# Stick-breaking attention: the weighted sums of head pairs 0 to 4 issued right behind the scores of a later pair, one step further on

## The chip, the core and the metric

One core of one Trainium2 chip runs the whole trunk as one program. The metric is the device time of one execution in microseconds (us). The kernel is written engine by engine: TensorE (PE), VectorE (DVE), ScalarE (ACT), GpSimd (POOL) and SyncE (SP) each have an instruction stream of their own, and they wait for each other on semaphores.

## The reference

The input is 256 frames of 1024 channels. Two layers: the first mixes over time with a state-space layer, the second with stick-breaking attention; each has a SwiGLU block before and after the mixer, and a gated embedding at its end. The change is in the attention, 16 heads of 64 channels:

```python
def stick_breaking_mixer(h, w_qkv, w_o):
    bsz, seq_len, _ = h.shape
    qkv = (h @ w_qkv).reshape(bsz, seq_len, 3, SB_HEADS, SB_HEAD_DIM)
...
        z = jnp.einsum('bhqd,bhkd->bhqk', qb, kb).astype(jnp.float32) * scale
...
        strict = s_pos < t_pos
        log_keep = jnp.where(strict, jax.nn.log_sigmoid(-z), 0.0)
        later = lax.cumsum(log_keep, axis=3, reverse=True) - log_keep
        att = jnp.where(strict, jnp.exp(jax.nn.log_sigmoid(z) + later), 0.0)
        outs.append(jnp.einsum('bhqk,bhkd->bhqd', att.astype(vb.dtype), vb))
    o = jnp.concatenate(outs, axis=2).transpose(0, 2, 1, 3).reshape(bsz, seq_len, D_MODEL)
    return o @ w_o
```

## The kernel before, in words

Every float32 weight matrix is streamed from HBM in chunks of 128x1024. For each chunk SP loads `raw`, ACT rounds it to `w_hi` (`split`, L662), DVE takes the rest as `w_lo` (L1070), and PE forms each product in three matmuls of 256 columns (`products`: L1667 w_hi by the high operand, L1668 w_lo by the high operand, L1669 w_hi by the low operand). Chunks go round in three buffers. A chunk of the attention has 24 such matmuls on PE.

The attention stage first makes the values. Then a loop of 18 steps (`for s in range(STEPS)`, written out in each engine's stream) works on the heads while PE goes on with weight chunks. Steps 0 to 11 hold the chunks of keys and queries, steps 12 to 17 those of the output matrix. Two heads, 2j and 2j+1, make pair j. The work on a head h:

- **scores(j)** on PE, in an even step s = 2j: keys by queries for both heads of the pair, into a PSUM bank for each head (L1957, L1960; 64 rows of the array each). They wait for `bank_taken`, the signal that DVE has scaled keys and queries out of PSUM.
- **softplus_part(h)** on ACT in step h: `z_abs` (L986), `z_exp` (L988), `z_log` (L992); then **drop_of(h)** on DVE (L1578), which needs `z_log`, and the masks on POOL (L500) and on DVE (L1585, **mask_later_keys**).
- **rounded_drop(h)** on ACT (L976) and **low_drop(h)** on DVE (L1571): `drop` as a high and a low part, `drop_both`.
- **exponent(h)** on PE at the end of step h+1 (L1925, four matmuls): the sums over later keys, added to the scores in PSUM. It waits for low_drop(h).
- **weights_of(h)** on ACT in step h+2 (L982): `att`, the exponential. It waits for exponent(h).
- **weighted_sums(j)** on PE (L1941, L1944; 64 columns of the array each): `att` by the values, both heads of a pair, into `o_bank`. Then ACT copies `o_bank` to the high part of the output operand (L1015) and DVE takes the low part (L1610), which frees `o_bank` for the next pair.

Scores and sums stand at the middle of the step's chunk, behind its first 12 matmuls, by a hook called `middle(s)`: scores in even steps, sums in odd ones from step 3, so sums(j) in step 2j+3. In each step of the loop, ACT's order in an odd step is weights_of(s-2), softplus_part(s), rounded_drop(s-1), split, and then the copy of `o_bank`; in an even step it is rounded_drop(s-1), weights_of(s-2), split, softplus_part(s). DVE's order in an odd step is drop_of(s), low_drop(s-1), split, mask, low part of `o_bank`; in an even one a tile of keys or queries (`take_kq`, L1542 queries, L1545 keys), low_drop(s-1), split, drop_of(s), mask. Queries are taken in steps 4, 8 and 12, whose scores need them at once; keys in steps 2, 6 and 10, whose scores don't.

Of the kernel before, what the change touches and what calls it, by code (L numbers as in the profile page):

```python
# [14 lines left out]
F32 = mybir.dt.float32  # L15
F32R = mybir.dt.float32r
BF16 = mybir.dt.bfloat16
ALU = mybir.AluOpType
ACT = mybir.ActivationFunctionType
# [4 lines left out]
HALF = [0, 0, 1, 0, 1, 0, 1, 0, 1, 0]  # L24
# [37 lines left out]
def hybrid_trunk(nc, x, p, ffn1_norm, ffn1_w1, ffn1_w3, ffn1_w2, mix_norm, ffn2_norm, ffn2_w1, ffn2_w3, ffn2_w2,  # L62
# [4 lines left out]
    KD = D // P  # L67
# [5 lines left out]
    NH, DH = 16, 64  # L73
# [4 lines left out]
    TAU, NC = 4, T // 4  # L78
    QG = 8
    STEPS = NH + 2  # L80
    DEPTH = 3
    norms = [ffn1_norm, mix_norm, ffn2_norm, ple_norm]
    norm_of = {"ffn1": 0, "s5": 1, "attn": 1, "ffn2": 2, "ple": 3}
# [2 lines left out]
    with ExitStack() as ctx:  # L86
# [14 lines left out]
        def sem(name):  # L101
            return ctx.enter_context(nc.semaphore(name))
# [14 lines left out]
        op_hi, op_lo = op_both[:, :, :, 0, :], op_both[:, :, :, 1, :]  # L117
# [56 lines left out]
        HW = T + P  # L174
        z_abs, z_exp, z_log, drop, att = (sb(name, [P, DEPTH, HW], at=mixer + 12 * KD * T + 4 * DEPTH * HW * i)
                                           for i, name in enumerate(("z_abs", "z_exp", "z_log", "drop", "att")))

        drop_both = sb("drop_both", [P, DEPTH, 2, HW], F32R, at=mixer + 12 * KD * T + 20 * DEPTH * HW)

# [48 lines left out]
        exponent_done, att_done, o_done = sem("exponent_done"), sem("att_done"), sem("o_done")  # L228
# [5 lines left out]
        op_hi_done, op_lo_done = sem("op_hi_done"), sem("op_lo_done")  # L234
# [102 lines left out]
        o_bank = acc[2][:, 0, :]  # L337
# [131 lines left out]
        def _(pool):  # L469
# [24 lines left out]
            def attention():  # L494

                for h in range(NH):
                    pool.wait_ge(drop_done, h + 1)
                    for c in (0, T):
                        d = drop[:, h % DEPTH, c:c + P]
                        pool.affine_select(out=d, in_=d, compare_op=ALU.is_gt, fill=0.0, base=0,  # L500
# [149 lines left out]
        def _(act):  # L650
# [13 lines left out]
            def split(n, width=1024):  # L664
                if n < n_chunks:
                    split_hi(n, n % RING, n // RING + 1, width)
# [289 lines left out]
            def attention(st, nxt):  # L956
                n0, o_set = st.n0, st.u + 1
                split(n0 + 3)
                for half in range(2):
                    for n in range(4 + 4 * half, 7 + 4 * half):  # L960
                        split(n0 + n)
                    act.wait_ge(r_ready, st.v + 1)
                    act.wait_ge(pe_done, n0 + 4 * half + 4)
                    for tb in range(TB):
                        act.activation(val[:, tb, 512 * half:512 * half + 512], val_bank[half][tb], ACT.Copy,
                                       scale=r_col[:, tb:tb + 1]).then_inc(bank_taken, 2)
                    split(n0 + 7 + 4 * half)
                act.preload_act_table_set("natural_log_exp_and_others")
                for n in (n0 + 12, n0 + 13):
                    split(n)  # L970

                def rounded_drop(h):
                    act.wait_ge(drop_masked, 2 * h + 2)
                    if h >= DEPTH:
                        act.wait_ge(exponent_done, h - DEPTH + 1)
                    act.activation(drop_both[:, h % DEPTH, 0], drop[:, h % DEPTH], ACT.Copy).then_inc(drop_hi_done, 1)  # L976

                def weights_of(h):
                    act.wait_ge(exponent_done, h + 1)
                    if h >= DEPTH:  # L980
                        act.wait_ge(o_done, h - DEPTH + 1)
                    act.activation(att[:, h % DEPTH], z_bank[h % Z_BANKS][:, 0:HW], ACT.Exp).then_inc(att_done, 1)  # L982

                def softplus_part(h):
                    act.wait_ge(z_done, h + 1)
                    act.activation(z_abs[:, h % DEPTH], z_bank[h % Z_BANKS][:, 0:HW], ACT.Abs).then_inc(abs_done, 1)  # L986
                    act.wait_ge(abs_done, h + 1)
                    act.activation(z_exp[:, h % DEPTH], z_abs[:, h % DEPTH], ACT.Exp, scale=-1.0).then_inc(exp_done, 1)  # L988
                    act.wait_ge(exp_done, h + 1)
                    if h >= DEPTH:  # L990
                        act.wait_ge(drop_done, h - DEPTH + 1)
                    act.activation(z_log[:, h % DEPTH], z_exp[:, h % DEPTH], ACT.Ln, bias=1.0).then_inc(log_done, 1)  # L992

                for s in range(STEPS):
                    if s % 2 == 0:
                        if s:
                            rounded_drop(s - 1)
                            weights_of(s - 2)
                        split(n0 + 14 + s)
                        if s < NH:  # L1000
                            softplus_part(s)
                    else:
                        if s > 1:
                            weights_of(s - 2)
                        if s == NH - 1:
                            rounded_drop(s - 1)
                        if s < NH:
                            softplus_part(s)
                            if s < NH - 1:
                                rounded_drop(s - 1)  # L1010
                            split(n0 + 14 + s)
                        if s >= 3:
                            j = (s - 3) // 2
                            act.wait_ge(o_done, 2 * j + 2)
                            act.activation(op_hi[:, HALF[o_set], j, :], o_bank, ACT.Copy).then_inc(op_hi_done, 1)  # L1015
                for j in range(NB - 2):
                    split(n0 + 31 + j)
                    prep(nxt.v, nxt.u, [j])
                split(n0 + 33)
                high_parts(nxt.v, nxt.u, 2)  # L1020
                high_parts(nxt.v, nxt.u, 3)
                square(nxt.v, 2)
                square(nxt.v, 3)
                split(n0 + 34)
# [42 lines left out]
        def _(dve):  # L1067
# [467 lines left out]
            def attention(st, nxt):  # L1535
                n0, o_set = st.n0, st.u + 1
# [50 lines left out]

                for s in range(STEPS):
                    if s % 2 == 0:
                        if 2 <= s <= 12:  # L1590
                            take_kq((s - 1) // 4 + 1, (s - 1) // 2 % 2)
                        if s:
                            low_drop(s - 1)
                        split(n0 + 14 + s)
                        if s < NH:
                            drop_of(s)
                            mask_later_keys(s)
                    else:
                        if s == NH - 1:
                            low_drop(s - 1)  # L1600
                        if s < NH:
                            drop_of(s)
                            if s < NH - 1:
                                low_drop(s - 1)
                            split(n0 + 14 + s)
                            mask_later_keys(s)
                        if s >= 3:
                            j = (s - 3) // 2
                            dve.wait_ge(op_hi_done, KD * o_set + j + 1)
                            dve.tensor_tensor(op_lo[:, HALF[o_set], j, :], o_bank, op_hi[:, HALF[o_set], j, :].bitcast(F32),  # L1610
                                              ALU.subtract).then_inc(op_lo_done, 1)
                for j in range(2):
                    dve.wait_ge(pe_done, n0 + 29 + j)
                    take_out(j)
# [50 lines left out]
        def _(pe):  # L1665
# [266 lines left out]
            def weighted_sums(j):  # L1932

                pe.wait_ge(att_done, 2 * j + 2)
                if j:
                    pe.wait_ge(op_lo_done, KD * o_set[0] + j)
                for first in (True, False):
                    for h in (2 * j, 2 * j + 1):
                        oh = o_bank[DH * (h % 2):DH * (h % 2) + DH, :]
                        if first:  # L1940
                            pe.matmul(oh, val[:, 0, h * DH:(h + 1) * DH], att[:, h % DEPTH, 0:T], start=True, stop=True,  # L1941
                                      skip_group_check=True)
                        else:
                            mm = pe.matmul(oh[:, P:T], val[:, 1, h * DH:(h + 1) * DH], att[:, h % DEPTH, T:HW], start=False,  # L1944
                                           stop=True, skip_group_check=True)
                mm.then_inc(o_done, 2)
# [17 lines left out]
            def middle(s):  # L1964
                if s % 2 == 0:
                    scores(s // 2)
                elif s >= 3:
                    weighted_sums((s - 3) // 2)

            o_set = [0]  # L1970

            def attention(st):
# [32 lines left out]

                for s in range(STEPS):
                    if s < 12:
# [258 lines left out]
```

## Time and profile before

| | us |
|---|---|
| median of 3 runs | 1065.75 (1064.26 to 1066.25) |
| the profiled execution's own time | 1065.61 |
| its span | 1063.9 |
| PE busy | 1046.9 (98%) |
| PE weight loads busy | 958.0 (90%) |
| DVE busy | 770.1 (72%) |
| ACT busy | 609.0 (57%) |
| POOL busy | 183.8 (17%) |

The span is what the trace covers, from the first instruction to the last; the execution's own time has 1.7 us around it. Busy time of PE counts overlapping matmuls as they are modelled, so 98% doesn't tell that nothing waits: waits of a few tenths of a microsecond show in the times at which matmuls start. The granted TensorE clock is 0.997 of full speed over the span, and the attention loop runs from about 755 to 831 us.

### The profile page before, as it was taken

How to read it: one execution, taken by the hardware profiler on the slowest of the kernel's cores; microseconds unless marked ns; L12 is line 12 of the kernel's file. 1: busy time of each engine (PE TensorE's matmuls, PEld its weight loads, DVE VectorE, ACT ScalarE, POOL GpSimd, SP SyncE). 2: the span in 40 equal slices, each digit the busy share in tenths (PEclk: the TensorE clock that was granted, in tenths of full speed). 3: DMA queues.
4: the chain of work that ended last, by engine and by line, in shares of the span. 5: the costliest groups of instructions: out<-in, count | busy, mean ns of one | idle time of the engine just before them, and what ended most of it. 6: DMA issues, size and time to landing. Idle time of an engine off the chain costs nothing.

```text
span 1063.9 us, 18870 instructions
## 1 busy us (share of the span) xinstructions
PE 1046.9 (98%) x7649; PEld 958.0 (90%) x7649; DVE 770.1 (72%) x943; ACT 609.0 (57%) x821; POOL 183.8 (17%) x196
## 2 busy tenths in 40 slices
PE   8999999999999999999999999999999999999997
PEld 8999999998898888888988888888999888888897
DVE  6778867899777767656887677566666777776566
ACT  6676655653265565544665555445677665655454
POOL 6999987300000000000000000000011000000000
PEclk9999999999999999999999999999999999999999
DMA  9765664531365656666556656666433566566652
GB/s 231 188 182 174 194 181 142 176 120 61 120 190 168 188 178 192 189 193 187 182 166 199 197 176 194 192 192 188 149 120 129 150 179 196 172 205 189 188 188 81
DMA packets 179679, 183.12 MB, mean 172 GB/s; under 512 B 16128, under 2 KB 173456, under 8 KB 179600
## 3 DMA queue, kind: packets, MB, share of 16 engines
q1 hardware_dynamic: 179456, 181.99, 56.8%
q8 instruction: 55, 0.90, 0.4%
q14 instruction: 24, 0.20, 0.1%
q10 hardware_dynamic: 144, 0.04, 0.0%
HBM read 180.95 MB, written 1.05 MB: 171 GB/s over the span
## 4 chain that ended last, share of the span: by engine, by line
PE 76%; DVE 9%; issue 5%; ACT 4%; POOL 3%; DMA 2%; SPq 0%; POOLq 0%; DVEq 0%; ACTq 0%
PE acc L2034 30%; PE acc L2036 15%; PE bank L1667 5%; PE bank L1668 5%; PE bank L1669 5%; DVE w_lo L1070 3%; PE acc L1667 3%; PE acc L1669 3%; PE acc L1668 3%; DMA raw<-in_ffn_w_dram 2%; ACT w_hi L662 2%; POOL tmp L512 2%; POOL small L512 1%; PE stat L1794 1%; POOL dense L580 1%
## 5 line engine op out<-in xcount | busy, mean ns | idle before, releaser
L1070 DVE TENSOR_TENSOR w_lo<-raw,w_hi 128x1024 fp32r<-128x1024 f32 x346 | 438.2, 1278 | 192.5 <-ACT w_hi L662 191.9
L662 ACT ACTIVATE w_hi<-raw 128x1024 fp32r<-128x1024 f32 x346 | 355.7, 1039 | 199.8 <-PE acc L2036 87.0
L2034 PE MATMUL acc<-op_both,w_hi 128*128 128x512 f32 x1056 | 368.8, 393 | 2.2 <-DVE w_lo L1070 1.4
L2036 PE MATMUL acc<-op_both,w_lo 128*128 128x256 f32 x1056 | 295.2, 280 | 0.0
L2034 PEld LDWEIGHTS acc<-op_both,w_hi 128*128 128x128 f32 x1056 | 198.2, 188 | 47.9 <-issue 4.2
L2036 PEld LDWEIGHTS acc<-op_both,w_lo 128*128 128x128 f32 x1056 | 198.3, 188 | 0.1
L2034 PE MATMUL acc<-g_all,w_hi 128*128 128x512 f32 x528 | 183.3, 392 | 0.1
L1667 PE MATMUL bank<-op_both,w_hi 128*128 128x256 f32 x584 | 168.7, 289 | 1.9 <-DVE op_both L1083 1.1
L1668 PE MATMUL bank<-op_both,w_lo 128*128 128x256 f32 x584 | 163.7, 280 | 0.0
L1669 PE MATMUL bank<-op_both,w_hi 128*128 128x256 f32 x584 | 163.7, 280 | 0.0
L2036 PE MATMUL acc<-g_all,w_lo 128*128 128x256 f32 x528 | 147.6, 280 | 0.0
L482 POOL TENSOR_TENSOR r_col<-mean_sq,minus_half 128x2 f32<-128x2 f32 x9 | 6.3, 695 | 763.4 <-DVE mean_sq L1107 763.4
L2034 PEld LDWEIGHTS acc<-g_all,w_hi 128*128 128x128 f32 x528 | 99.1, 188 | 22.3 <-issue 0.4
L1667 PEld LDWEIGHTS bank<-op_both,w_hi 128*128 128x128 f32 x584 | 110.0, 188 | 6.3 <-issue 3.7
L1668 PEld LDWEIGHTS bank<-op_both,w_lo 128*128 128x128 f32 x584 | 110.1, 188 | 0.1
L1669 PEld LDWEIGHTS bank<-op_both,w_hi 128*128 128x128 f32 x584 | 109.9, 188 | 0.0
L2036 PEld LDWEIGHTS acc<-g_all,w_lo 128*128 128x128 f32 x528 | 99.1, 188 | 0.0
L761 ACT ACTIVATE low_part<-acc 128x512 f32<-128x512 f32 x78 | 46.5, 596 | 54.0 <-PE acc L2036 54.0
L770 ACT ACTIVATE silu<-a_n 128x512 f32<-128x512 f32 x33 | 20.9, 632 | 55.1 <-DVE a_n L1257 55.1
L1667 PE MATMUL acc<-g_hi,w_hi 128*128 128x256 f32 x176 | 50.0, 284 | 0.1
L1669 PE MATMUL acc<-g_lo,w_hi 128*128 128x256 f32 x176 | 49.3, 280 | 0.0
L1668 PE MATMUL acc<-g_hi,w_lo 128*128 128x256 f32 x176 | 49.3, 280 | 0.0
(329 smaller groups left out, 1539.8 us busy)
## 6 DMA issues: line engine op xcount, KB each, us to landing
raw<-in_ffn_w_dram SPq DMA_DIRECT2D x258, 512.0 KB, 4.3
raw<-in_sb_w_qkv_dram SPq DMA_DIRECT2D x24, 512.0 KB, 3.6
raw<-in_s_w_glu_dram SPq DMA_DIRECT2D x16, 512.0 KB, 3.5
raw<-in_ple_gate_dram SPq DMA_DIRECT2D x16, 512.0 KB, 3.6
raw<-in_s_w_in_dram SPq DMA_DIRECT2D x8, 512.0 KB, 3.5
raw<-in_sb_w_o_dram SPq DMA_DIRECT2D x8, 512.0 KB, 3.5
raw<-in_ffn_w_dram SPq DMA_DIRECT2D x12, 256.0 KB, 3.3
raw<-in_ple_proj_dram SPq DMA_DIRECT2D x4, 512.0 KB, 3.6
```

Of the source, the lines that this page charges most:

```text
L512: link(pool.tensor_tensor(o, a, b, op))
L580: pool.tensor_tensor(o, xy[0], xy[1], op).then_inc(dense_ready, 1)
L662: act.activation(w_hi[:, slot, 0:width], raw[:, slot, 0:width], ACT.Copy).then_inc(hi_done, 1)
L761: act.activation(low_part[:, h], pairs[h][:, :, 1, :], ACT.Copy).then_inc(low_copied, 1)
L770: act.activation(silu[:, :, :], a_n[:, :, :], ACT.Silu).then_inc(silu_done, 1)
L1070: dve.tensor_tensor(w_lo[:, slot, 0:width], raw[:, slot, 0:width], w_hi[:, slot, 0:width].bitcast(F32), ALU.subtract).then_inc(lo_done, 1)
L1667: pe.matmul(o, wh, xh, start=start, stop=False, skip_group_check=True)
L1668: pe.matmul(o, wl, xh, start=False, stop=False, skip_group_check=True)
L1669: return pe.matmul(o, wh, xl, start=False, stop=stop, skip_group_check=True)
L1794: mm = pe.transpose(stat[:, P * q:P * q + P], w_in_state[:, second, 4 * i + q].rearrange("p t e h -> p (t e h)"), ident[:, :])
L2034: pe.matmul(pairs[h][:, m].rearrange("p i t -> p (i t)"), wh, x.rearrange("p i t -> p (i t)"), start=first, stop=False, skip_group_check=True)
L2036: return pe.matmul(pairs[h][:, m, 0, :], wl, x[:, 0, :], start=False, stop=last, skip_group_check=True)
```

## The change

A table `SUMS_AT` gives the step of each pair's weighted sums. Pairs 0 to 4 go to step 2j+4 (4, 6, 8, 10, 12), which is even, so that `middle(s)` issues scores(j+2) and right behind them sums(j). Pairs 5 to 7 stay at 2j+3 (13, 15, 17). Step 12 has sums(4) and step 13 sums(5). The copy of `o_bank` on ACT and its low part on DVE move with them: they stand at the end of the same even step, behind softplus_part and mask. Nothing is added or taken away, and no other wait is touched.

```diff
+    SUMS_AT = {2 * j + (4 if j < 5 else 3): j for j in range(NH // 2)}
...
                             split(n0 + 14 + s)
-                        if s >= 3:
-                            j = (s - 3) // 2
-                            act.wait_ge(o_done, 2 * j + 2)
-                            act.activation(op_hi[:, HALF[o_set], j, :], o_bank, ACT.Copy).then_inc(op_hi_done, 1)
+                    if s in SUMS_AT:
+                        j = SUMS_AT[s]
+                        act.wait_ge(o_done, 2 * j + 2)
+                        act.activation(op_hi[:, HALF[o_set], j, :], o_bank, ACT.Copy).then_inc(op_hi_done, 1)
...
-                        if s >= 3:
-                            j = (s - 3) // 2
-                            dve.wait_ge(op_hi_done, KD * o_set + j + 1)
-                            dve.tensor_tensor(op_lo[:, HALF[o_set], j, :], o_bank, op_hi[:, HALF[o_set], j, :].bitcast(F32),
-                                              ALU.subtract).then_inc(op_lo_done, 1)
+                    if s in SUMS_AT:
+                        j = SUMS_AT[s]
+                        dve.wait_ge(op_hi_done, KD * o_set + j + 1)
+                        dve.tensor_tensor(op_lo[:, HALF[o_set], j, :], o_bank, op_hi[:, HALF[o_set], j, :].bitcast(F32),
+                                          ALU.subtract).then_inc(op_lo_done, 1)
...
             def middle(s):
                 if s % 2 == 0:
                     scores(s // 2)
-                elif s >= 3:
-                    weighted_sums((s - 3) // 2)
+                if s in SUMS_AT:
+                    weighted_sums(SUMS_AT[s])
```

One line is added above all of these, so every line below it has a number one higher in the changed kernel (L1925 becomes L1926).

On PE, the middle of step 4. Before: scores(2) alone, between the two halves of the chunk:

```order
L1669 MATMUL bank<-op_both,w_hi 128x256
L1957 MATMUL misc<-qT,kT 128x256
L1957 MATMUL acc<-qT,kT 128x256
L1960 MATMUL misc<-qT,kT 128x128
L1960 MATMUL acc<-qT,kT 128x128
L1667 MATMUL bank<-op_both,w_hi 128x256
```

Now, at the same place:

```order
L1670 MATMUL bank<-op_both,w_hi 128x256
L1958 MATMUL misc<-qT,kT 128x256
L1958 MATMUL acc<-qT,kT 128x256
L1961 MATMUL misc<-qT,kT 128x128
L1961 MATMUL acc<-qT,kT 128x128
L1942 MATMUL acc<-att,val 64x256 x2
L1945 MATMUL acc<-att,val 64x128 x2
L1668 MATMUL bank<-op_both,w_hi 128x256
```

The four matmuls of sums(0) now stand between scores(2) and the second half of the chunk of step 4, ahead of exponent(3); the middle of step 3 is empty.

On ACT, steps 4 and 5 (`att` is weights_of, `z_abs` to `z_log` softplus_part, `drop_both` rounded_drop, `op_both` the copy of `o_bank`). Before, from the copy that ends step 3:

```order
L1015 ACTIVATE op_both<-acc 128x256
L976 ACTIVATE drop_both<-drop 128x384
L982 ACTIVATE att<-acc 128x384
L662 ACTIVATE w_hi<-raw 128x1024
L986 ACTIVATE z_abs<-misc 128x384
L988 ACTIVATE z_exp<-z_abs 128x384
L992 ACTIVATE z_log<-z_exp 128x384
L982 ACTIVATE att<-acc 128x384
L986 ACTIVATE z_abs<-acc 128x384
```

Now:

```order
L977 ACTIVATE drop_both<-drop 128x384
L983 ACTIVATE att<-acc 128x384
L663 ACTIVATE w_hi<-raw 128x1024
L987 ACTIVATE z_abs<-misc 128x384
L989 ACTIVATE z_exp<-z_abs 128x384
L993 ACTIVATE z_log<-z_exp 128x384
L1016 ACTIVATE op_both<-acc 128x256
L983 ACTIVATE att<-acc 128x384
L987 ACTIVATE z_abs<-acc 128x384
```

The copy moved from the end of the odd step to the end of the even one, between `z_log` and the `att` that opens the odd step. DVE's low part moved in the same way, from ahead of `take_kq` to behind the mask of the even step.

## Rows read from the trace of the kernel before

**Rows 1.** The page, busy time by engine.
```profile
PE 1046.9 (98%) x7649; PEld 958.0 (90%) x7649; DVE 770.1 (72%) x943; ACT 609.0 (57%) x821; POOL 183.8 (17%) x196
```

**Rows 2.** One line's instructions (L1957), who ended its engine's idle time: us, times.
```profile
  DVE qT L1542: 0.9, 3
```

**Rows 3.** PE in order of time, steps 3 and 4: start, length, line, out<-in.
```profile
765.29 0.34 PE L1925 MATMUL acc<-drop_both,minus_tri 128*128 128x384 f32 x1
765.47 0.22 PE L1925 MATMUL acc<-drop_both,minus_ones 128*128 128x128 f32 x1
...
767.16 0.28 PE L1669 MATMUL bank<-op_both,w_hi 128*128 128x256 f32 x1
767.37 0.65 PE L1941 MATMUL acc<-att,val 128*64 128x256 f32 x4
...
768.17 0.39 PE L1667 MATMUL bank<-op_both,w_hi 128*128 128x256 f32 x1
768.39 0.28 PE L1668 MATMUL bank<-op_both,w_lo 128*128 128x256 f32 x1
...
769.70 0.34 PE L1925 MATMUL acc<-drop_both,minus_tri 128*128 128x384 f32 x1
...
771.56 0.28 PE L1669 MATMUL bank<-op_both,w_hi 128*128 128x256 f32 x1
771.94 0.48 PE L1957 MATMUL misc<-qT,kT 64*128 64x256 f32 x1
...
772.59 0.27 PE L1960 MATMUL acc<-qT,kT 64*128 64x128 f32 x1
772.79 0.39 PE L1667 MATMUL bank<-op_both,w_hi 128*128 128x256 f32 x1
773.02 0.28 PE L1668 MATMUL bank<-op_both,w_lo 128*128 128x256 f32 x1
...
774.31 0.34 PE L1925 MATMUL acc<-drop_both,minus_tri 128*128 128x384 f32 x1
```

**Rows 4.** ACT in order of time, step 3 and the start of step 5.
```profile
766.01 0.49 ACT L982 ACTIVATE att<-acc 128x384 f32<-128x384 f32 x1 [0.52 <-PE acc L1925]
...
767.90 0.51 ACT L976 ACTIVATE drop_both<-drop 128x384 fp32r<-128x384 f32 x1
...
769.27 0.36 ACT L1015 ACTIVATE op_both<-acc 128x256 fp32r<-128x256 f32 x1
...
775.03 0.49 ACT L982 ACTIVATE att<-acc 128x384 f32<-128x384 f32 x1 [0.52 <-PE acc L1925]
```

**Rows 5.** DVE in order of time, step 3 and the start of step 4.
```profile
768.50 0.55 DVE L1571 TENSOR_TENSOR drop_both<-drop,drop_both 128x384 fp32r<-128x384 f32 x1
769.39 1.23 DVE L1070 TENSOR_TENSOR w_lo<-raw,w_hi 128x1024 fp32r<-128x1024 f32 x1 [0.34 <-ACT w_hi L662]
770.54 0.43 DVE L1585 TENSOR_TENSOR acc<-acc,later_keys 128x256 f32<-128x256 f32 x1
770.87 0.41 DVE L1610 TENSOR_TENSOR op_both<-acc,op_both 128x256 fp32r<-128x256 f32 x1
771.20 0.68 DVE L1542 SCALAR_TENSOR_TENSOR qT<-bank,r_row 128x512 f32<-128x512 f32 x1
```

**Rows 6.** PE in order of time, the exponent that waits, at the loop's end.
```profile
825.83 0.45 PE L1925 MATMUL acc<-drop_both,minus_tri 128*128 128x384 f32 x1 [0.36 <-DVE drop_both L1571]
826.11 0.22 PE L1925 MATMUL acc<-drop_both,minus_ones 128*128 128x128 f32 x1
```

**Rows 7.** PE in order of time, state-space stage: column modes one behind the other.
```profile
222.85 1.08 PE L1862 MATMUL bank<-scratch,ident 128*32 128x128 f32 x32
223.75 0.41 PE L1880 MATMUL stat<-r_diag,ones 128*32 128x64 f32 x8
...
231.06 1.08 PE L1862 MATMUL bank<-scratch,ident 128*32 128x128 f32 x32
232.07 1.09 PE L1838 MATMUL stat<-within,u_steps 128*64 128x128 f32 x16
```

## The prediction

> **What bounds the kernel now.** The page comes first: PE is busy for 1046.9 of 1063.9 us [rows 1], so the kernel is as long as PE's stream, and a change that only reorders PE's work can bring what PE loses at the seams or between them, and no more. So I went to the order of time on PE in the attention loop [rows 3] and looked at starts, since lengths overlap. Inside a chunk one matmul starts about 0.117 us behind the last: 11 of them from 773.02 to 774.31. The detour for sums(0) takes 768.39 - 767.16 = 1.23 us from the last matmul ahead of it to the second behind it, where two steps of 0.117 would do: it costs 1.00 us. Of that 0.80 is the block (767.37 to 768.17), 0.09 the late start in front and 0.11 the slow first matmul behind. Scores cost as much: block 0.85 (771.94 to 772.79), 0.11 behind it.
>
> Next, who is late. PE waits in two places only. Scores of steps 4, 8 and 12 wait for the queries (0.9 us over three [rows 2], of which the plain change of block would take some). At 771.94 the scores start 0.38 behind the last matmul instead of 0.21, so 0.17 is lost each time; DVE's tile ends at 771.20 + 0.68 = 771.88 [rows 5], and 0.06 is the signal. The other is the last exponent, outside the change.
>
> The view that decides is the third: the slack of the waits that do not show. exponent(2) starts at 769.70 [rows 3]. Its low_drop(2) is done at 768.50 + 0.55 = 769.05 [rows 5], so it could start at 769.11: slack 0.59 us. I followed this back. low_drop(2) stands behind rounded_drop(2) (767.90 [rows 4]), that stands on ACT behind softplus_part(3), and that behind weights_of(1), which starts at 766.01 after an idle 0.52 for exponent(1), issued at 765.29. So there is a **ring** on ACT, DVE and PE: exponent of an odd head, `att`, softplus of the next odd head, rounded and low part of the even head, exponent of the even head. From exponent(1) to the moment at which exponent(2) could start it is 769.11 - 765.29 = 3.82 us: 0.72 to `att` (775.03 - 774.31 gives the same), 2.49 to the low part, 0.55 and 0.06. PE needs 4.41 for the same stretch (765.29 to 769.70), and the ring is hidden.
>
> **The change, part by part.**
>
> 1. Seams. Each pair's sums cost four changes of the array's form with the scores (full to row halves, back, full to column halves, back); now it is three, row halves straight to column halves. A change costs 0.09 in front and 0.11 in the first matmul, 0.20 together. What does the direct one cost? Its form (row halves to column halves) is nowhere in this trace. The bounds are 0, if the sums' weights slip in behind the scores (nothing in the rows excludes it), and 0.40, two full changes. The nearest rows are in the state-space stage [rows 7]: the same 32 matmuls take 0.90 when the next block has the same form (222.85 to 223.75), 1.01 when it has another (231.06 to 232.07), so a direct change costs 0.11 up to the next block's start. From the last score matmul (772.59) to the return at 772.79 it is 0.20, 0.11 of streaming and 0.09. I take the same for the direct one: sums start 0.20 behind the last score matmul, block 0.80. PE's work falls by 0.20 for each of five pairs: -1.0 us.
>
> 2. The ring, against this. From scores to the next exponent it is now 774.31 - 771.94 = 2.37; with the sums between it is 3.17. exponent(odd) therefore comes 0.80 later after the scores, and `att`, everything behind it on ACT and low_drop(even) with it, for ACT has nothing to do in that time but the copy of `o_bank` (0.36 [rows 4]), which fits into the idle 0.52 that grows to 1.3. PE in turn has an empty middle in the odd step: 4.41 - 1.00 = 3.41 from exponent(odd) to exponent(even). The ring still takes 3.82. So PE waits 0.41 in steps 3, 5, 7, 9 and 11: +2.05 us. Step 13 still has its own sums and does not wait.
>
> 3. Restart. An exponent that waited starts slowly: 0.28 to its second matmul (825.83 to 826.11 [rows 6]) where 0.18 is usual (765.29 to 765.47). That is 0.10 for a stall; it counts only in the steps whose next scores are not held by the queries, 5 and 9: +0.2. Below that, 0 if it drains into the next waits; above, 0.5.
>
> 4. The queries. DVE's low part of `o_bank` leaves its place ahead of the queries (770.87, 0.33 to the next start [rows 5]). From low_drop(2) to scores(2) it then takes 771.94 - 768.50 - 0.33 = 3.11 us. Since exponent(2) can start 0.61 after low_drop(2) starts, the queries allow scores 2.50 after that exponent. PE alone would be there after 2.07 (from 769.70 to the plain start at 771.77). So steps 4, 8 and 12 wait 0.43 for queries instead of 0.17: +0.26 each, +0.8 us. The cover that hid this chain was the sums in the odd step.
>
> 5. The copies. The low part of `o_bank` in the even step stands behind the mask while DVE waits for the next logarithm; sums(j+1) come two steps later, and sums(5) in step 13 over 1 us after it. Nothing. Loads on SP, the weight chunks' splits and POOL's masks keep their places and have a step or more in hand: nothing.
>
> Sum: -1.0 + 2.05 + 0.2 + 0.8 = **+2.0 us** against the profiled execution of 1065.61, which lies 0.14 below the median of 1065.75. From the median: **1067.8 us**. A measurement of this kernel tells about 0.2%, 2.1 us, from no change, so this forecast lies just within that line. It is all there by step 14, whose scores should start 2.0 later than before.
>
> **The rivals.**
>
> - *The direct change of form costs double* (chance 13%). Place: between the last score matmul and the first of the sums, five times. If the interval is 0.40 and not 0.20, each step's exponent and its ring are later by as much, since the ring is what ends last: +1.0 more, 1068.8. The point from which it counts as slower by over 0.2% is 0.23. For it: rows to columns is a bigger turn than columns to columns. Against: [rows 7] and the equal price of all changes in [rows 3].
> - *PE stays the only bound* (10%), the one on the other side. Place: ACT in the odd steps. If softplus of the odd head did not have to stand behind `att` there, or DVE took the low part sooner, the 0.59 of slack would not be used up, and only the gains were left: -1.0 from the seams and 3 x 0.17 for queries that no longer wait, together -1.5, 1064.2. It decides if the exponent of the even head starts within 3.41 of the odd one. For it: PE at 98% and ACT at 57% [rows 1]. Against: ACT's order, and the 0.72 from exponent to `att`, the same in both steps [rows 3, 4]. The Trainium skill's page TensorEngine Tiling (Array Packing), Key Properties, says that a change of tiling mode drains TensorE while a change of tile does not; by that rule alone, one drain fewer for each pair, the kernel becomes faster by about 1 us. The rows agree on the drain; they only put a longer chain beside it.
> - *The direct change is free* (7%): +1.0 instead of +2.0, 1066.8. For it: weights are fetched ahead of running matmuls inside a chunk. Against: in [rows 7] a change is never free. The page TensorE: Matmul & The Clock Gate, Part 2, has the weight load pulled ahead of running matmuls, which would give this result; no row shows it across a change of form.
>
> That the sums do not move where the text says is excluded by the instruction order shown ahead: exponent(3) stands behind them.
>
> **How the numbers follow.** The forecast has 70%. Its parts are good to some 0.5 us (restart 0 to 0.5; each of the eight waits is rounded at 0.02 or so), and medians of three runs scatter by some 0.7 us (the runs shown go from 1064.26 to 1066.25). Against the line of 2.1 us it gives slower by over 0.2% in a bit under half of its cases, the rest within. The first rival is slower nearly always; the second is within mostly and faster in a third; the third is within. Together: slower 0.43, same 0.53, faster 0.04. The range goes from 1065.0 (the free change with its scatter and part of the way to the second rival, the rest of which is left out) to 1069.4 (double change with scatter).
>
> **What would show it.** In the changed profile: (a) the sums' first matmul 0.20 behind the last score matmul in step 4, exponent(3) 3.17 behind the first score; (b) PE idle of about 0.4 before the exponents of heads 2, 4, 6, 8, 10, put down to DVE's low_drop (L1572), each time 3.82 behind the exponent before; (c) scores of steps 4, 8, 12 put down to the queries (L1543), with 2.50 from the exponent ahead; from one score to the next about 9.5 where queries are taken, about 9.2 where keys are; (d) ACT idle ahead of `att` in odd steps about 1 us, not 0.52; (e) everything ahead of step 3 unchanged, everything behind step 14 shifted by one amount. The forecast is wrong if (b) is missing: then the ring was not as read. It is wrong in size if the interval in (a) differs, 5 times its error.

## The result and the profile after

| | before | after |
|---|---|---|
| median of the runs | 1065.03 us (18 runs, 1063.9 to 1066.36) | 1067.72 us (18 runs, 1065.75 to 1069.84) |
| ratio | | 1.0024, 95% interval 1.0017 to 1.0031 |
| span of the profiled execution | 1063.9 us | 1066.6 us |
| loop, first score matmul of step 2 to that of step 14 | 53.64 us | 55.69 us |

The change makes the kernel slower, by 2.7 us in this comparison (1.8 to 3.3 by the interval). The forecast was +2.0, 1067.8 us, with the three runs of before that were known then (1065.75) as its base; over 18 runs before stands at 1065.03. That the median after lies within 0.1 us of the forecast is luck: the difference is off by 0.7, and the base by as much the other way. Where the time went is read from the rows of three stretches: up to the first scores, from there to the scores of step 2, and the part of the loop that the change touches. The rows of before:

```profile
0.00:755.55 755.55, 746.05 (x5638) 687.13 (x5638) 555.81 (x653) 425.89 (x549) 171.31 (x161) 1.00 0.59 177
755.55:762.91 7.36, 7.36 (x61) 7.02 (x60) 4.97 (x8) 6.14 (x11) 1.33 (x4) 1.00 0.38 127
762.91:816.55 53.64, 53.36 (x433) 48.63 (x432) 36.75 (x61) 41.69 (x79) 7.97 (x24) 1.00 0.37 119
```

And of after. The columns are the stretch, its length, the busy time of PE, of PE's weight loads, of DVE, ACT and POOL, then the granted clock and the share and rate of the DMAs:

```profile
0.00:756.30 756.30, 747.37 (x5637) 688.71 (x5637) 552.88 (x653) 426.31 (x549) 169.81 (x161) 1.00 0.59 176
756.30:763.67 7.37, 7.37 (x61) 7.02 (x61) 4.98 (x8) 6.14 (x11) 1.33 (x4) 1.00 0.38 126
763.67:819.36 55.69, 53.62 (x433) 48.57 (x432) 36.76 (x61) 41.90 (x79) 8.01 (x24) 1.00 0.37 115
```

The same 433 PE instructions take 2.05 us longer, and PE is busy in them for 0.26 us more only, by the view's modelled ends: the rest is waiting. Of the 2.7 us between the two spans, 0.75 lie ahead of the loop, where both programs issue the same instructions; that is scatter, and the last section shows how large it is.

PE in steps 3 and 4 of the changed kernel, in order of time (start, length, line, out<-in), to be laid beside [rows 3]:

```profile
766.05 0.34 PE L1926 MATMUL acc<-drop_both,minus_tri 128*128 128x384 f32 x1
...
769.33 0.28 PE L1670 MATMUL bank<-op_both,w_hi 128*128 128x256 f32 x1
769.87 0.44 PE L1926 MATMUL acc<-drop_both,minus_tri 128*128 128x384 f32 x1 [0.27 <-DVE drop_both L1572]
770.15 0.22 PE L1926 MATMUL acc<-drop_both,minus_ones 128*128 128x128 f32 x1
...
771.84 0.28 PE L1670 MATMUL bank<-op_both,w_hi 128*128 128x256 f32 x1
772.36 0.48 PE L1958 MATMUL misc<-qT,kT 64*128 64x256 f32 x1 [0.24 <-DVE qT L1543]
...
773.01 0.27 PE L1961 MATMUL acc<-qT,kT 64*128 64x128 f32 x1
773.22 0.65 PE L1942 MATMUL acc<-att,val 128*64 128x256 f32 x4
773.70 0.39 PE L1945 MATMUL acc<-att,val 128*64 128x128 f32 x4
774.02 0.38 PE L1668 MATMUL bank<-op_both,w_hi 128*128 128x256 f32 x1
...
775.54 0.34 PE L1926 MATMUL acc<-drop_both,minus_tri 128*128 128x384 f32 x1
```

exponent(2) starts 3.82 behind exponent(1) (766.05 to 769.87), the ring's own time to the hundredth. The last matmul ahead of it started at 769.33, so PE was ready at 769.45: 0.42 late. The bracket says 0.27 because idle time is counted from the modelled end of that matmul (769.33 + 0.28), while a matmul that need not wait starts before that end. After the wait its second matmul comes 0.28 behind the first, where 0.18 is usual. The scores start 2.49 behind the exponent, for they wait for the queries. The sums start 0.21 behind the last score matmul and take 0.80, and exponent(3) stands 3.18 behind the first score.

ACT, from the last part of softplus in step 4 to the rounded part of head 4, beside [rows 4]:

```profile
774.41 0.53 ACT L993 ACTIVATE z_log<-z_exp 128x384 f32<-128x384 f32 x1
774.84 0.37 ACT L1016 ACTIVATE op_both<-acc 128x256 fp32r<-128x256 f32 x1
776.26 0.49 ACT L983 ACTIVATE att<-acc 128x384 f32<-128x384 f32 x1 [1.05 <-PE acc L1926]
776.65 0.49 ACT L987 ACTIVATE z_abs<-acc 128x384 f32<-128x384 f32 x1
777.17 0.53 ACT L989 ACTIVATE z_exp<-z_abs 128x384 f32<-128x384 f32 x1
777.73 0.53 ACT L993 ACTIVATE z_log<-z_exp 128x384 f32<-128x384 f32 x1
778.16 0.51 ACT L977 ACTIVATE drop_both<-drop 128x384 fp32r<-128x384 f32 x1
```

The idle time ahead of `att` is 1.05 us where it was 0.52. In all that time the scores of the odd head lie ready for ACT, but softplus stands behind `att` in its order, and `att` waits for exponent(3); it starts 0.72 behind that exponent's start, as before.

PE's waits in the whole loop, where this view showed one of 0.4 us before, that of the last exponent (who waited, for whom, us in all, times, longest). Being counted from modelled ends, it left out the 0.17 that the queries cost in three places:

```profile
PE acc L1926 <- DVE drop_both L1572: 1.2, 4, 0.4
PE misc L1958 <- DVE qT L1543: 0.7, 3, 0.3
PE misc L1926 <- DVE drop_both L1572: 0.5, 2, 0.3
```

Six waits for low parts: the one that was there before (0.4) and five new ones, for the even heads 2 to 10; three for queries.

### The profile page after: what moved, and what is told of

It is laid out like the page before. It is cut to its first block, busy times and chain, and to the rows that moved or that the text cites. A ratio compares the mean times of both kernels' runs of the same rounds, so it can differ in the third digit from the quotient of the medians.

```text
span 1066.6 us, 18870 instructions
## 1 busy us (share of the span) xinstructions
PE 1048.4 (98%) x7649; PEld 959.4 (90%) x7649; DVE 767.2 (72%) x943; ACT 609.6 (57%) x821; POOL 182.3 (17%) x196
## 3 DMA queue, kind: packets, MB, share of 16 engines
HBM read 180.95 MB, written 1.05 MB: 171 GB/s over the span
## 4 chain that ended last, share of the span: by engine, by line
PE 62%; DVE 9%; issue 5%; ACT 4%; DMA 1%; POOL 0%; POOLq 0%; DVEq 0%; ACTq 0%
PE acc L2035 29%; PE acc L2037 15%; DVE w_lo L1071 3%; PE bank L1668 2%; ACT w_hi L663 2%; PE bank L1669 2%; PE bank L1670 2%; PE acc L1668 2%; DMA raw<-in_ffn_w_dram 1%; PE acc L1670 1%; PE acc L1669 1%; DVE a_n L1258 0%; DVE a_n L1254 0%; PE acc L1942 0%; PE acc L1926 0%
```

## The experiments

Loop means the first score matmul of step 2 to that of step 14 throughout.

| kernel | loop, us | S to exponent of even head | median, us | ratio to before, 95% interval |
|---|---|---|---|---|
| before | 53.64 | 6.78 | | |
| the change, again | 55.68 | 7.00 | 1067.66 | 1.0019, 1.001 to 1.0028 |
| change, ACT order | 52.28 | 6.57 | 1064.25 | 0.9984, 0.9975 to 0.9993 |
| change, queries early | 54.73 | 7.00 | 1066.53 | 1.0008, 0.9999 to 1.0017 |
| change, sums apart | 56.68 | 7.19 | 1068.78 | 1.0028, 1.0018 to 1.0039 |
| before, ACT order | 55.84 | 7.23 | 1067.73 | 1.0024, 1.0014 to 1.0033 |
| change, both edits | 52.13 | 6.56 | 1063.50 | 0.9985, 0.9976 to 0.9994 |
| before, queries early | 53.14 | 6.78 | 1064.96 | 0.9996, 0.9987 to 1.0005 |
| change, both, pair 5 too | 51.13 | 6.56 | 1063.06 | 0.998, 0.9971 to 0.9989 |

S is the first score matmul of an even step, here of step 4 or later, and the exponent is that of the pair's even head, at the end of the step behind. The last kernel has the sums of pair 5 in step 14, outside the loop as it is measured here, so 1.00 us of its difference is moved and not saved; its own paragraph gives the longer stretch. The kernel before had a median of 1065.76 us (30 runs) beside the first four kernels and 1065.22 (33 runs) beside the others; each ratio is to the one beside it.

**The change, again.**

> The changed kernel once more. Ring theory: from the first score matmul of step 2 to that of step 14 it is 55.7 us (53.64 before), PE waits about 0.26 behind a slow start before each of exponents 2, 4, 6, 8, 10, total +2.0 to +2.7 us. If instead the extra time lay outside the attention loop, the loop would be 53.6 us and the rest of the span longer.

Measured: loop 55.68, the same five stalls at the same places. The first scores start at 754.63 us here and at 756.31 in the first execution, of one and the same program. The loss is in the loop.

**The change, with ACT's odd steps in another order.** Steps 15 and 17 keep the old one.

```diff
                     else:
-                        if s > 1:
+                        if s >= NH - 1:
                             weights_of(s - 2)
...
                             if s < NH - 1:
                                 rounded_drop(s - 1)
+                                if s > 1:
+                                    weights_of(s - 2)
                             split(n0 + 14 + s)
```

> The changed kernel with ACT's odd steps in another order: softplus and the rounded part first, the exponential of head s-2 behind them. Ring theory: exponent(odd) no longer stands ahead of softplus(odd), so the low part of the even head is done about S + 5.5 instead of S + 6.94 (S the first score matmul), PE reaches the exponent at S + 6.58 and does not wait, queries end about S + 8.5 and do not hold the scores either. Loop from step 2 to step 14: 52.1 us, against 53.64 before and 55.69 now; total about 1.5 us faster than before, 3.5 faster than the change. Seam theory (the direct change of form costs double): only little is won, loop 55 us or more. Theory that the queries alone hold PE: waits of steps 4, 8, 12 stay, loop 54.5 or more.

Measured: loop 52.28, -3.40 against the change and -1.36 against before; total 0.16% faster than before. ACT now, in steps 4 and 5:

```profile
772.94 0.53 ACT L993 ACTIVATE z_log<-z_exp 128x384 f32<-128x384 f32 x1
773.37 0.37 ACT L1018 ACTIVATE op_both<-acc 128x256 fp32r<-128x256 f32 x1
773.64 0.48 ACT L987 ACTIVATE z_abs<-acc 128x384 f32<-128x384 f32 x1
...
775.14 0.51 ACT L977 ACTIVATE drop_both<-drop 128x384 fp32r<-128x384 f32 x1
775.56 0.47 ACT L983 ACTIVATE att<-acc 128x384 f32<-128x384 f32 x1
```

softplus of the odd head starts at once, without the 1.05 us of idle time, and PE starts exponent(4) 3.41 behind exponent(3) (774.06 to 777.47), its own pace. Nothing that PE does was changed. So the loss was ACT's order against PE's order, as the ring has it, and the gains of the change (seams and queries) are real and lie under it. The loop was expected at 52.1; what it takes more is in step 4, whose scores still wait about 0.2 for the queries (they start 2.29 behind the exponent, against 2.07 in steps 6 to 12).

**The change, with the queries scaled early.**

```diff
-                        if 2 <= s <= 12:
+                        if s in (2, 6, 10):
                             take_kq((s - 1) // 4 + 1, (s - 1) // 2 % 2)
...
                             if s < NH - 1:
                                 low_drop(s - 1)
+                            if s in (3, 7, 11):
+                                take_kq(s // 4 + 1, s // 2 % 2)
                             split(n0 + 14 + s)
```

> The changed kernel with DVE's scaling of the queries moved from the start of steps 4, 8, 12 to the odd step before, right behind the low part. Ring theory: the ring is untouched, PE still waits for the low part in steps 3, 5, 7, 9, 11, but scores now come 2.17 behind each exponent instead of 2.50 in three places: -1.0 us against the change, loop 54.7 us, +1.05 against before. Theory that the queries alone hold PE: all of the loss comes back, loop 53.6 or less.

Measured: loop 54.73, -0.96. From one score to the next it is now 9.18 throughout, where it alternated between 9.19 and 9.49; exponents of even heads stay 7.00 behind the scores. The queries held PE for 0.3 in three places and no more; the ring held it in all five.

**The change, with the sums behind the scores but not joined to them.**

```diff
             def middle(s):
                 if s % 2 == 0:
                     scores(s // 2)
-                if s in SUMS_AT:
+                elif s in SUMS_AT:
                     weighted_sums(SUMS_AT[s])
+
+            def later(s):
+                if s % 2 == 0 and s in SUMS_AT:
+                    weighted_sums(SUMS_AT[s])
...
-                        chunk_a(n, n % RING, s % 2, bank[s // 2 % 2], u, hooks={4 * (s % 2) + 1: lambda: middle(s)})
+                        chunk_a(n, n % RING, s % 2, bank[s // 2 % 2], u, hooks={4 * (s % 2) + 1: lambda: middle(s), 4 * (s % 2) + 2: lambda: later(s)})
...
-                        out_part(s - 12, range(4), hooks={1: lambda: middle(s)})
+                        out_part(s - 12, range(4), hooks={1: lambda: middle(s), 2: lambda: later(s)})
```

> The changed kernel with the weighted sums still in the even step, but 6 matmuls behind the scores and not joined to them, so that all four changes of the array's form are back. Ring theory with a seam of 0.20: exponent(odd) another 0.20 later in five steps, and the ring passes each on in full: loop 56.7 us, +1.0 against the change, +3.0 against before. If the ring did not hold PE, +1.0 in seams would be all and the waits before the even heads' exponents would shrink. If the direct change of form already costs double: no difference from the change.

Measured: loop 56.68, +0.99, 0.20 for each pair. PE in step 4:

```profile
772.50 0.27 PE L1961 MATMUL acc<-qT,kT 64*128 64x128 f32 x1
772.70 0.38 PE L1668 MATMUL bank<-op_both,w_hi 128*128 128x256 f32 x1
772.92 0.28 PE L1669 MATMUL bank<-op_both,w_lo 128*128 128x256 f32 x1
...
773.40 0.28 PE L1670 MATMUL bank<-op_both,w_hi 128*128 128x256 f32 x1
773.61 0.65 PE L1942 MATMUL acc<-att,val 128*64 128x256 f32 x4
```

Back to the full array and out of it again: 0.22 instead of 0.12 behind the first matmul, 0.21 instead of 0.12 in front of the sums. Going directly costs one such change. The five exponents of odd heads come 0.20 later, and those of the even heads as well (7.19 behind the scores, where it was 7.00). The waits ahead of the even heads did not shrink: each of these exponents still starts 0.54 or 0.55 behind the last matmul. So what is added ahead of an odd head's exponent passes through ACT in full. Had the ring not held PE, the extra work would have gone into these waits.

**The kernel before, with ACT's new order.** The first diff, on the kernel before.

> The kernel before with only ACT's odd steps in the new order (softplus and rounded part ahead of the exponential of head s-2). Ring theory: the ring was hidden by 0.59 us, so opening it brings only what hangs on the queries: they end some 0.4 earlier, the three waits of 0.17 go, -0.5 us, loop 53.1 us. If ACT's order were a gain by itself, it would be about as large here as on the change (3 us or more).

Measured: loop 55.84, +2.20; total +0.24%. The expectation missed clearly, and the ring is not the reason. The waits and PE in step 5, then ACT there:

```profile
PEld acc L1943 <- ACT att L982: 3.6, 6, 0.6
PE acc L1943 <- ACT att L982: 2.3, 6, 0.4
```

```profile
775.37 0.28 PE L1671 MATMUL bank<-op_both,w_hi 128*128 128x256 f32 x1
776.03 0.65 PE L1943 MATMUL acc<-att,val 128*64 128x256 f32 x4 [0.39 <-ACT att L982]
```

```profile
775.10 0.51 ACT L976 ACTIVATE drop_both<-drop 128x384 fp32r<-128x384 f32 x1
775.51 0.47 ACT L982 ACTIVATE att<-acc 128x384 f32<-128x384 f32 x1
```

In the kernel before, the sums of pair j stand in the middle of the very odd step at whose start ACT makes `att` of head 2j+1. With `att` behind softplus it is ready at 775.98, and PE, whose last matmul started at 775.37, starts the sums at 776.03 instead of 775.58: 0.45 lost in six steps, 2.7 us, against the expected gain of 0.5 for the queries. 2.7 - 0.5 = 2.2, which is all of it; nothing is left for a gain that ACT's order would bring by itself. I had asked of the new order who waits for the exponential's *place* on ACT, and not who waits for its *result*.

**The change, with both edits.** The first two diffs together.

> The changed kernel with both edits, ACT's new order and the early queries. Ring theory: nothing waits from step 3 to step 13; same loop as with ACT's new order alone, 52.1 us, 1.5 us faster than before. If queries still held the scores with ACT's new order, this is faster than that one by up to 0.5.

Measured: loop 52.13, -1.51 against before and 0.15 less than with ACT's order alone, total -0.15%. PE waits nowhere between step 2 and step 14; only the last exponent still waits.

**The kernel before, with the queries scaled early.** The second diff, on the kernel before.

> The kernel before with only the early queries. The three waits of 0.17 go: -0.5 us, loop 53.1 us; no wait before the exponents of even heads. If the queries held more than that, the gain is above 1 us.

Measured: loop 53.14, -0.50, as expected; the exponents of even heads stay 6.78 behind the scores. The total doesn't tell it from no change.

**Both edits, and pair 5 too.**

```diff
-    SUMS_AT = {2 * j + (4 if j < 5 else 3): j for j in range(NH // 2)}
+    SUMS_AT = {2 * j + (4 if j < 6 else 3): j for j in range(NH // 2)}
```

> The changed kernel with both edits, and the sums of pair 5 in step 14 too, right behind scores(7). One change of form less: -0.2 us against the kernel with both edits, to be seen in the trace (from the first score matmul of step 2 to the end of the loop) and not in the times; 1.7 us faster than before. If the exponent of head 14 or 15 then waits longer for its low part, the gain is lost there.

Measured: total 0.20% faster than before (interval 0.11% to 0.29%). It is the lowest median of all, but its interval overlaps that of both edits; the trace tells them apart. From the first score of step 2 to the last matmul of the sums it is 62.83 us (761.66 to 824.49), 63.37 with both edits (762.55 to 825.92) and 64.88 before (762.91 to 827.79). So 0.54 more, where 0.2 was expected for the seam. The rest is at the end, where the expectation feared a loss: from exponent(14) to exponent(15) it takes 3.59 where it took 3.91. ACT in step 15 shows why, first with both edits alone, then with pair 5 too:

```profile
817.77 0.49 ACT L983 ACTIVATE att<-acc 128x384 f32<-128x384 f32 x1 [0.52 <-PE acc L1930]
818.49 0.52 ACT L977 ACTIVATE drop_both<-drop 128x384 fp32r<-128x384 f32 x1 [0.22 <-POOL drop L501]
818.91 0.47 ACT L987 ACTIVATE z_abs<-acc 128x384 f32<-128x384 f32 x1
```

```profile
816.68 0.49 ACT L983 ACTIVATE att<-acc 128x384 f32<-128x384 f32 x1 [1.04 <-PE acc L1930]
817.07 0.52 ACT L977 ACTIVATE drop_both<-drop 128x384 fp32r<-128x384 f32 x1
817.48 0.48 ACT L987 ACTIVATE z_abs<-acc 128x384 f32<-128x384 f32 x1
```

With the sums between scores(7) and exponent(13), `att` starts 1.31 behind the end of `z_log` and not 0.51, and by then POOL's mask for head 14 is done (it ends at 816.56, ahead of `att`; with both edits alone at 818.46, behind it). The rounded part follows `att` after 0.39 and not after 0.72, and softplus(15), for which the last exponent waits, gains these 0.33.

## Why the prediction was right

It was right in sign, size and place. Its steps, one by one:

1. *Seams, -1.0.* The direct change of form was to cost 0.20 and does: the sums start 0.21 behind the last score matmul, block 0.80. Taking the joint apart gives the five fifths of a microsecond back, +0.99. Both bounds, 0 and 0.40, are out, and with them the first and the third rival. The nearest row was from another stage and other forms [rows 7], and held. The third rival had the weights fetched ahead of the running matmuls; across the change of form they are not, the sums' first weight load starts at 773.21 and its matmul at 773.22.
2. *The ring, +2.05.* 3.82 us from exponent to exponent, in all five steps, 0.42 late each time. ACT's order alone takes it away. The second rival, PE as the only bound, is what the kernel becomes then: -1.36 with that order, -1.51 with the queries too, which is the number that the rival gave. It was right on what the gains are worth and wrong on what was in front of them.
3. *Restart, +0.2.* The slow first matmul of an exponent that waited is in every one of the five (0.28). In steps 6 and 10 the scores start 2.18 or 2.19 behind it, where 2.07 is PE's own: 0.2 for the two. From one score to the next it is 9.18 or 9.19 where keys are taken, forecast 9.2.
4. *The queries, +0.8.* Scores start 2.49 or 2.50 behind the exponent (forecast 2.50), where it was 2.24: 0.8 for the three. From one score to the next it is 9.49 (forecast 9.5). Taken away, this wait gives back 0.96, as had been expected of that experiment (1.0).
5. *The copies, nothing.* The copy of `o_bank` on ACT ends at 775.21 and `att` starts at 776.26: covered, as said.

With the measured terms the sum is -1.0 + 5 x 0.42 + 0.2 + 0.8 = 2.1. The loop was to take 2.0 more, and takes 2.05 and 2.04. The totals differ by 2.7 and 1.9 us in the two comparisons. Whether anything of the change lies outside the loop can't be told from these: the stretch behind the scores of step 14 is 247.3 us long before (1063.9 - 816.55) and 247.2 after (1066.6 - 819.36), the one ahead of the first scores scatters. The line of 0.2%, 2.1 us, that the prediction drew falls between the two differences, 2.7 and 1.9, so which side of it the kernel comes out on is for the scatter to decide, as its near-even chances for "slower" and "same" have it. Both intervals leave out no change.

The misses are in the expectations. The loop of the kernel before with ACT's new order was forecast from the ring alone; its sums were left out. And moving pair 5 too brought 0.54 where 0.2 was expected, for the end of the loop had not been followed.

## What to carry to other kernels

An engine that is busy 98% of the time can be one edit away from being held by a loop through other engines, if that loop takes nearly as long as its own work. So measure the slack of each wait, also of those that never show, before moving work out of the stretch that such a wait spans. Here PE's stretch from exponent to exponent had 0.59 us of slack (4.41 against 3.82), and 1.0 us of work was moved out of it. And two orders belong together: the later sums lose 2 us with ACT's old order and win 1.4 with the new one, while the new order with the early sums loses 2.2; either edit tried alone looks like a mistake.

## What the runs showed that had not been expected

- The array's change of form costs the same for the forms of this loop, row halves straight to column halves among them. The first matmul of the new form starts 0.20 or 0.21 behind the last of the old one, where 0.12 (0.11 for 128 columns) is usual, and its own successor comes another 0.1 late (0.22 or 0.23 and not 0.12 on the return to the full array; for row halves 772.36 to 772.68, then 772.68 to 772.90). The sums take 0.80 whichever form lay ahead of them. A return to the full array between scores and sums costs 0.20 (0.99 for five).
- The slow start of an exponent that waited goes with its weight load, and not with the length of the wait. PE's weight loads in the changed kernel, exponent(1), which doesn't wait, and exponent(2), which does:

```profile
765.93 0.19 PEld L1926 LDWEIGHTS acc<-drop_both,minus_tri 128*128 128x128 f32 x1
769.87 0.19 PEld L1926 LDWEIGHTS acc<-drop_both,minus_tri 128*128 128x128 f32 x1 [0.47 <-DVE drop_both L1572]
```

  The first load starts 0.12 ahead of its matmul (766.05), the second with it (769.87). exponent(0) shows it best: in the kernel before its low part ends at 760.68, just in time, and it starts at 760.73, only 0.12 behind the matmul ahead. Yet its weights load at 760.73 too, and its second matmul comes 0.28 behind. A wait that leaves no gap can still cost 0.10.
- Up to the first scores all ten profiled executions issue the same instructions, and reach these scores between 753.89 and 756.31 us. These 2.4 us of scatter are more than the effect of the change; the stretch from the first scores to those of step 2 is 7.36 or 7.37 in all of them. An effect of 0.5 us is read from the start times in the loop with ease, and from the totals not at all.
